# Rounded and remainder products of an expert layer, in blocks of two tiles

**Trace summary.** The page is one execution under the profiler, slowest core; times in us unless marked ns, Lnnn a source line. Parts: engine busy times, 40 slices in busy tenths (PEclk is TensorE's granted clock), DMA queues, the critical chain, the costliest instruction groups (busy, mean ns, idle before and its releaser), DMA issues.

```text
span 2413.6 us, 43505 instructions
## 1 busy us (share of the span) xinstructions
PE 2310.5 (96%) x17700; PEld 2099.3 (87%) x17700; DVE 1559.1 (65%) x2008; ACT 1355.6 (56%) x1930; POOL 482.8 (20%) x302
## 2 busy tenths in 40 slices
PE   7999999999999993999999999999999999999997
PEld 6887788888878983999999999999999999999996
DVE  5433343312233573788888888888888888888884
ACT  5024454423231231777767777777777776767773
POOL 1032212344430353110210210210110111111010
PEclk9999999999999996999999999999999999999999
DMA  8211111233353446788988988988988988988982
GB/s 204 53 40 27 30 30 32 64 97 91 101 175 118 140 145 216 231 292 293 311 288 293 316 288 294 316 286 295 315 285 297 313 286 295 302 290 291 302 290 69
DMA packets 398210, 506.87 MB, mean 210 GB/s; under 512 B 32658, under 2 KB 254505, under 8 KB 398032
## 3 DMA queue, kind: packets, MB, share of 16 engines
q1 hardware_dynamic: 390464, 478.91, 59.1%
q0 software_dynamic: 7568, 25.44, 5.2%
HBM read 478.94 MB, written 25.36 MB: 209 GB/s over the span
## 4 chain that ended last, share of the span: by engine, by line
PE 87%; DVE 5%; ACT 4%; issue 2%; DMA 1%; POOL 1%; SPq 0%; DVEq 0%; POOLq 0%
PE ps L2014 33%; PE ps L1680 25%; PE ps L2017 16%; PE ps L1914 4%; ACT w_hi L1125 2%; PE ps L1706 2%; DVE w_lo L560 2%; PE ps L1828 1%; PE ps L1838 1%; PE ps L2053 1%; PE ps L2004 1%; PE ps L2005 1%; PE ps L2054 1%; DMA m_raw<-in_w_in 0%; DVE act_f L1620 0%
## 5 line engine op out<-in xcount | busy, mean ns | idle before, releaser
L560 DVE TENSOR_TENSOR w_lo<-raw,w_hi 128x2048 bf16<-128x2048 f32 x380 | 867.2, 2285 | 157.4 <-ACT w_hi L1125 157.0
L1125 ACT ACTIVATE w_hi<-raw 128x2048 fp32r<-128x2048 f32 x384 | 731.8, 1907 | 0.0
L2014 PE MATMUL ps<-x_hl,w_hi 128*128 128x320 f32 x4096 | 727.6, 320 | 3.5 <-DVE x_hl L1601 3.5
L2014 PEld LDWEIGHTS ps<-x_hl,w_hi 128*128 128x128 f32 x4096 | 605.7, 189 | 4.2 <-issue 3.8
L2017 PE MATMUL ps<-x_b,w_lo 128*128 128x160 bf16 x4096 | 372.8, 234 | 0.0
L2014 PE MATMUL ps<-act_hl,w_hi 128*128 128x320 f32 x2048 | 339.9, 316 | 0.0
L2017 PEld LDWEIGHTS ps<-x_b,w_lo 128*128 128x128 bf16 x4096 | 271.3, 98 | 52.5 <-issue 0.2
L2014 PEld LDWEIGHTS ps<-act_hl,w_hi 128*128 128x128 f32 x2048 | 301.5, 188 | 1.4
L913 POOL DMA_INDIRECT y_out<-ye_p,idx_scatter x16 | 82.9, 5178 | 783.5 <-DVE ye_s L1641 783.5
L1144 ACT ACTIVATE lows<-ps 128x320 f32<-128x320 f32 x256 | 112.3, 439 | 201.9 <-PE ps L2017 201.9
L2017 PE MATMUL ps<-act_b,w_lo 128*128 128x160 bf16 x2048 | 169.5, 233 | 0.0
(11 more groups left out here) (247 smaller groups left out, 2717.0 us busy)
## 6 DMA issues: line engine op xcount, KB each, us to landing
raw<-in_w_g SPq DMA_DIRECT2D x64, 2048.0 KB, 9.5
raw<-in_w_u SPq DMA_DIRECT2D x64, 2048.0 KB, 9.7
raw<-in_w_d SPq DMA_DIRECT2D x64, 2048.0 KB, 10.3
m_raw<-in_w_in SPq DMA_DIRECT2D x48, 512.0 KB, 5.1
h_raw<-in_w_in SPq DMA_DIRECT2D x12, 512.0 KB, 4.2
m_w<-in_w_na SPq DMA_DIRECT2D x24, 256.0 KB, 2.8
m_w<-in_w_fo SPq DMA_DIRECT2D x24, 256.0 KB, 3.0
x_in<-in_x SPq DMA_DIRECT2D x10, 512.0 KB, 4.3
```

What stands on the lines that cost most here:

```text
L560: engine.tensor_tensor(unit(w_lo, v), raw_half(v), unit(w_hi, v).bitcast(F32), ALU.subtract)\
L1125: act.activation(unit(w_hi, w), raw_half(w), ACT.Copy).then_inc(hi_ready, 1)
L2014: pe.matmul(out, unit(w_hi, v)[:, k, cols], hl[:, k, :, :].rearrange("p a n -> p (a n)"), start=k == 0, stop=False)
```

**Old kernel.**

- time, median of 3 (lowest to highest): 2416.55 us (2413.19 to 2418.34)
- profiled execution, its span: 2413.6 us
- TensorE (PE) busy: 2310.5 us, 96%
- VectorE (DVE) busy: 1559.1 us, 65%
- ScalarE (ACT) busy: 1355.6 us, 56%
- GpSimd (POOL) busy: 482.8 us, 20%
- chain that ended last: PE 87%, DVE 5%, ACT 4%, issue 2%, DMA 1%, POOL 1%

**Reference program.**

```python
def one_expert(args):
    xc, wg, wu, wd = args          # (cap, 1024), (1024, 2048), (1024, 2048), (2048, 1024)
    a = xc @ wg
    b = xc @ wu
    return (jax.nn.silu(a) * b) @ wd

ye = lax.map(one_expert, (xe, w_gate_e, w_up_e, w_down_e))
ye = ye * gates[..., None].astype(ye.dtype)
```

**Modification.** Tiles of gate and up go in twos. All rounded products of both tiles (four banks) come first, then all remainder products. The next expert's token transposes stand between the two kinds, two at a time (four in the last block), instead of behind a tile. In the down projection the first two tiles are handled the same way (12 + 12 rounded, 4 + 4 rounded, then 16 + 16 remainder products), and the transposes back stand between the kinds. VectorE takes the third part of the next tokens after the last low sums are added; the rest of its and ScalarE's order is unchanged.

```diff
-X_FIRST = 4
-D_FIRST = (FT - 4, FT // 2)
-X_STEPS = (4, 5, 6)
+X_TURNS = {2: (0, 1), 4: (2, 3), 6: (4, 5), 8: (6, 7), 10: (8, 9), 12: (10, 11), 14: (12, 13, 14, 15)}
+D_FIRST = FT - 4
+X_STEPS = (4, 6)
...
                 add_lows(FT - 1)
+                if e + 1 < EXPERTS:
+                    expert_tokens(e + 1, 2)
                 gated_up(FT - 1)
                 act_low(7)
...
+            def expert_turn(n, i):
+                k, prompt = i // 2, i % 2
...
+                if prompt:
+                    op = pe.transpose(bank(b, P, first=col + CAP_S), xg_p[:, P * k:P * k + P], ident[:, :])
+                else:
+                    op = pe.transpose(bank(b, P, first=col), xg_s[:, P * k:P * k + P], ident[:, :])
+                if i in (5, 11, 15):
                     op.then_inc(x_tr, 1)
...
+            def high_products(out, v, cols, hl, part):
                 for k in part:
                     pe.matmul(out, unit(w_hi, v)[:, k, cols], hl[:, k, :, :].rearrange("p a n -> p (a n)"),
                               start=k == 0, stop=False)
+
+            def low_products(out, n, v, cols, b):
+                for k in range(n):
                     op = pe.matmul(out[:, CAP:2 * CAP], unit(w_lo, v)[:, k, cols], b[:, k, :],
                                    start=False, stop=k == n - 1)
                 return op
...
+            def gate_and_up_high(e, j):
                 for n in range(2):
                     v = j // 2 * 2 + n
                     if j % 2 == 0:
                         wait_split(pe, e, v)
+                    high_products(bank(2 * (j % GU_PAIRS) + n, 2 * CAP), v, slice(P * (j % 2), P * (j % 2) + P),
+                                  x_hl, range(KT))
+
+            def gate_and_up_low(j):
+                for n in range(2):
+                    op = low_products(bank(2 * (j % GU_PAIRS) + n, 2 * CAP), KT, j // 2 * 2 + n,
+                                      slice(P * (j % 2), P * (j % 2) + P), x_b)
                 op.then_inc(gu_ready, 1)
...
             for e in range(EXPERTS):
-                for j in range(1, FT):
-                    if j >= GU_PAIRS:
-                        pe.wait_ge(gu_added, e * FT + (j - GU_PAIRS + 1))
-                    tile_of_gate_and_up(e, j)
-                    if j == X_FIRST:
-                        pe.wait_ge(y_ready, e * 4 + 1)
-                    if 0 <= j - X_FIRST < KT and e + 1 < EXPERTS:
-                        expert_transposes(e + 1, j - X_FIRST)
+                for j in range(2, FT, 2):
+                    for tile in (j, j + 1):
+                        if tile >= GU_PAIRS:
+                            pe.wait_ge(gu_added, e * FT + (tile - GU_PAIRS + 1))
+                        gate_and_up_high(e, tile)
+                    if e + 1 < EXPERTS:
+                        for i in X_TURNS.get(j, ()):
+                            if i == 0:
+                                pe.wait_ge(y_ready, e * 4 + 1)
+                            expert_turn(e + 1, i)
+                    for tile in (j, j + 1):
+                        gate_and_up_low(tile)
...
                 pe.wait_ge(gu_added, e * FT + (FT - 1))
                 pe.wait_ge(act_ready, e * 8 + 6)
                 for d in range(2):
                     wait_split(pe, e, 16 + d)
-                    down(d, 0, D_FIRST[d])
-                for d in range(KT):
-                    if d >= 2:
-                        wait_split(pe, e, 16 + d)
-                        pe.wait_ge(yT_ready, e * KT + (d - 1))
-                        op = down(d, 0, FT)
-                    else:
-                        pe.wait_ge(act_ready, e * 8 + 8)
-                        op = down(d, D_FIRST[d], FT)
-                    op.then_inc(down_ready, 1)
-                    if d >= 1:
-                        back(d - 1)
+                    down_high(d, 0, D_FIRST)
+                pe.wait_ge(act_ready, e * 8 + 8)
+                for d in range(2):
+                    down_high(d, D_FIRST, FT)
+                for d in range(2):
+                    down_low(d)
+                for d in range(2, KT):
+                    wait_split(pe, e, 16 + d)
+                    pe.wait_ge(yT_ready, e * KT + (d - 1))
+                    down_high(d, 0, FT)
+                    if d == 2:
+                        back(0)
+                    back(d - 1)
+                    down_low(d)
 
                 if e + 1 < EXPERTS:
                     pe.wait_ge(x_ready, e + 2)
                     pe.wait_ge(x_b_ready, e + 2)
                     pe.wait_ge(y_ready, e * 4 + 3)
-                    tile_of_gate_and_up(e + 1, 0)
+                    for j in range(2):
+                        gate_and_up_high(e + 1, j)
                 back(KT - 1)
+                if e + 1 < EXPERTS:
+                    for j in range(2):
+                        gate_and_up_low(j)
```

More of the change, by code:

```diff
@@ L1992, in _ @@
             op.then_inc(r_tr, 1)
-            def expert_transposes(n, k):
+            def expert_turn(n, i):
+                k, prompt = i // 2, i % 2
                 part = k // 3
@@ L1999, in expert_transposes @@
                 col = CAP * (k - k0)
-                if k == 0:
+                if i == 0:
                     pe.wait_ge(gathered, 32 * (n + 1))
-                if k == X_PARTS[2][1]:
+                if i == 2 * X_PARTS[2][1]:
                     pe.wait_ge(x_out, 3 * n + 1)
-                pe.transpose(bank(b, P, first=col), xg_s[:, P * k:P * k + P], ident[:, :])
-                op = pe.transpose(bank(b, P, first=col + CAP_S), xg_p[:, P * k:P * k + P], ident[:, :])
-                if k in (2, 5, 7):
+                if prompt:
[3 more added lines that the diff above has]
+                if i in (5, 11, 15):
                     op.then_inc(x_tr, 1)
-            def split_product(out, n, v, cols, hl, b, part=None):
-                part = part or range(n)
+            def high_products(out, v, cols, hl, part):
                 for k in part:
@@ L2015, in split_product @@
                               start=k == 0, stop=False)
-                for k in part:
+            def low_products(out, n, v, cols, b):
+                for k in range(n):
                     op = pe.matmul(out[:, CAP:2 * CAP], unit(w_lo, v)[:, k, cols], b[:, k, :],
@@ L2019, in split_product @@
                 return op
-            def tile_of_gate_and_up(e, j):
-                b = 2 * (j % GU_PAIRS)
+            def gate_and_up_high(e, j):
                 for n in range(2):
@@ L2026, in tile_of_gate_and_up @@
                         wait_split(pe, e, v)
-                    op = split_product(bank(b + n, 2 * CAP), KT, v, slice(P * (j % 2), P * (j % 2) + P), x_hl, x_b)
+                    high_products(bank(2 * (j % GU_PAIRS) + n, 2 * CAP), v, slice(P * (j % 2), P * (j % 2) + P),
[4 more added lines that the diff above has]
+                                      slice(P * (j % 2), P * (j % 2) + P), x_b)
                 op.then_inc(gu_ready, 1)
             pe.sem_inc(down_ready, KT)
-            for k in range(KT):
-                expert_transposes(0, k)
+            for i in range(2 * KT):
+                expert_turn(0, i)
             pe.wait_ge(first_units, LEAD)
@@ L2035, in _ @@
             pe.wait_ge(x_b_ready, 1)
-            tile_of_gate_and_up(0, 0)
+            for j in range(2):
+                gate_and_up_high(0, j)
+            for j in range(2):
+                gate_and_up_low(j)
             for e in range(EXPERTS):
-                for j in range(1, FT):
-                    if j >= GU_PAIRS:
-                        pe.wait_ge(gu_added, e * FT + (j - GU_PAIRS + 1))
-                    tile_of_gate_and_up(e, j)
-                    if j == X_FIRST:
-                        pe.wait_ge(y_ready, e * 4 + 1)
-                    if 0 <= j - X_FIRST < KT and e + 1 < EXPERTS:
-                        expert_transposes(e + 1, j - X_FIRST)
+                for j in range(2, FT, 2):
[5 more added lines that the diff above has]
+                        for i in X_TURNS.get(j, ()):
+                            if i == 0:
+                                pe.wait_ge(y_ready, e * 4 + 1)
+                            expert_turn(e + 1, i)
+                    for tile in (j, j + 1):
+                        gate_and_up_low(tile)
                 def back(d):
@@ L2055, in back, with down_high, down_low @@
                       .then_inc(y_tr, 1)
-                def down(d, k0, k1):
-                    return split_product(bank(4 + d % 2, 2 * CAP), FT, 16 + d, slice(0, P), act_hl, act_b,
-                                         range(k0, k1))
+                def down_high(d, k0, k1):
+                    high_products(bank(4 + d % 2, 2 * CAP), 16 + d, slice(0, P), act_hl, range(k0, k1))
+                def down_low(d):
+                    low_products(bank(4 + d % 2, 2 * CAP), FT, 16 + d, slice(0, P), act_b).then_inc(down_ready, 1)
                 pe.wait_ge(gu_added, e * FT + (FT - 1))
```

**Estimate beforehand.** From about 1100 us TensorE's own stream was taken as the bound, if the others keep up. +3.0 + 0.6 - 2.4 - 0.4 = +0.8 us per expert, about 13 us in 16, gave 2430 us, range 2400 to 2456.

**Effect.** Change in run time: +2.3%.

The changed kernel takes 2470.64 us (2468.8 to 2473.12), before 2416.19 us: ratio 1.0227, interval 1.0213 to 1.0242. It is slower by 54 us, four times what was forecast (13 us) and beyond the range.

The account below looks back on a forecast made before the run.

Parts of the forecast that it names:

- +3.0: End of gate and up: 7.7 us chain from tile 14 against 4.7 us of TensorE work, 3.0 us new stall per expert.
- +0.6: Down: back transposes ahead of remainder products, so the 0.9 us wait for yT loses cover; 0.6 us more per expert.
- -2.4: TensorE's stream: 42 groups per expert become 15, 27 switches fewer at 0.09 us each, 2.4 us saved.
- -0.4: Transposes now inside a switch save at most 0.09 us at 15 places; 0.4 us per expert taken.
- The named way to a faster time: Transposes save the whole 1.3 us and down loses no cover: -0.7 us per expert, 2405 us; faster overall given 0.24.

**Why the prediction was wrong in size.**

The forecast was slower by 13 us, as a sum per expert of +3.0 (a new wait at the end of gate and up), +0.6 (less cover in down), -2.4 (27 switches between rounded and remainder products fewer, 0.09 us each) and -0.4 (transposes inside a switch). The direction and the cause were right: the change makes TensorE wait for act, the activations that the down projection multiplies. The size was 41 us too small.

**The main cause.** TensorE stands still for 3.3 us per expert between gate and up and down, 16 times, 53 us in all, where before it did not wait there. The last results of gate and up need 7.7 us on ScalarE and VectorE, from tile 14's sums to the last remainder of act, in the kernel before and after alike. Before, TensorE had a whole tile 15 and two groups of down to do in that time. Now tile 14 is finished only 1.1 us before tile 15, and down offers 3.6 us of products ahead of the wait. Putting only the last two tiles of the kernel before into this form, all else untouched, made it 42.6 us slower. Taking the last six tiles apart again, with down in its old order, removed this wait wholly and gave 2399.4 us, 0.9931 of before.

**The wait (+3.0): 3.3 us measured.** Right in mechanism and nearly in size; the 0.3 us more are hand-overs that the sum left out (ScalarE starts 0.2 us after tile 14's last product, TensorE 0.06 us after the last remainder of act). Another thing that it left out shows only when the last block is taken apart. With the last block alone in single tiles 19.5 us came back, not the 43 us that the chain from tile 14 would give, because then ScalarE was itself late. In a block tile 13 is ready 1.1 us after tile 12, and ScalarE, which first rounds a weight unit and does act and silu for tile 12, copies it 2.2 us late. In the changed kernel it has caught up when tile 14 comes (it waits 0.84 us for it). With the last block single, tile 14 comes sooner and is copied 1.7 us late. TensorE shows no wait for that within gate and up, where a tile has to wait only for the sums three tiles back; it meets the lateness where gate and up ends. Three blocks in single tiles let ScalarE catch up, and these waits went to zero.

**Less cover in down (+0.6): 0.7 us.** TensorE's waits for down's results ahead of their transposes (yT) grew from 1.1 to 1.85 us per expert, from start to start. With the old order of down back, 33.6 us came back, among them, per expert, these 0.7 us and 0.9 us of cover ahead of act.

**The saving (-2.4 and -0.4): -1.0 us. This is the step that failed**, and with 1.8 us per expert it makes up 29 of the 41 us. Gate and up became 1.2 us shorter (58.69 to 57.49 us), and down, its waits set aside, 0.2 us longer. Two things in it were wrong.

The switch was sized from groups of 8 and of 12 products, whose difference is too small to carry an extrapolation. Four single groups of 1.785 us take 7.14 us; a block takes 7.16 us with its two transposes, 6.94 us without: 0.067 us per switch instead of 0.09 us, 1.6 us for the 24 of gate and up.

The transposes had the wrong sign: between a rounded group and a remainder group each takes 0.11 us, 0.22 us a pair. Behind a tile, in the kernel before, a pair lengthened the stream by about 0.18 us (from the remainder products to the next rounded ones 0.70 us with a pair between, 0.53 us without):

```profile
1522.92 0.73 PE L2017 MATMUL ps<-x_b,w_lo 128*128 128x160 bf16 x8
...
1523.62 1.42 PE L2014 MATMUL ps<-x_hl,w_hi 128*128 128x320 f32 x8
1524.88 0.73 PE L2017 MATMUL ps<-x_b,w_lo 128*128 128x160 bf16 x8
1525.41 1.42 PE L2014 MATMUL ps<-x_hl,w_hi 128*128 128x320 f32 x8
```

They do not hide in the switch: the eight pairs of an expert's tokens cost about 0.3 us more. Down's eight pairs of transposes back cost as much more (an estimate from the same pair times), which outweighs its three saved switches of 0.2 us together and fits the 0.2 us that down grew.

**The sum.** +3.3 + 0.7 - 1.0 is +3.0 us per expert, 48.5 us in 16. About 3 us more came from a lower clock in three experts of the profile, and 2.8 us lie ahead of the experts: together the 54 us measured.

**The named way to a faster time** (transposes saving all of 1.3 us, down losing no cover) did not happen in either half.

**What to carry to other kernels.**

Batching work on the bound engine changes not only its own stream but the times at which its results come ready; the last results then come ready together, with less work left to cover the chain behind them. A consumer that was fed evenly is fed in twos and can fall late where spare buffers hide it, and the bound engine meets that lateness at the next full dependency. Before batching up to such a point, add up the fixed chain from the last results to the first consumer and the work that covers it, and leave the last steps unbatched: here that, with down put back in its old order, turned a loss of 54 us into a gain of 17 us. A fixed cost per group is better sized from the longest groups in the trace than from a small difference between short ones.

**What the runs showed of the hardware.**

After the 2.1 us wait in the kernel with only its last two tiles in twos, TensorE's granted clock averaged 0.61 from 1586.5 to 1590 us, that is, part of it at 1.2 instead of 2.4 GHz, and 8 rounded products took 2.29 us from start to start against 1.26 us. In that kernel this followed the wait in 12 of 16 experts. In the changed kernel, waits of the same kind (0.6 and 2.3 us) were followed by it in three of sixteen experts only: in one of them 32 remainder products lasted 4.03 us instead of 2.39 us, with a granted clock of 0.68 from 1776 to 1780 us. Why in these and not in the others is not shown. TensorE's products took up to 1.6 us more behind such a wait; the expert as a whole took 0.5 us more in the first kernel, where down's 0.9 us wait for yT went away for it, and 0.8 to 1.6 us in the changed one. The Trainium skill, "TensorE: Matmul & The Clock Gate", Part 1, says that a monitor of TensorE's activity gates its clock at half or full rate; these traces agree, with products at nearly half speed behind a wait.
